# Hyena and pooling block on eight cores: another order of TensorE's work between the frequency blocks, four pooling result buffers, eight banks for the inverse

### What is the reference?

```python
h = rms_norm(x, g_norm)
proj = h @ w_in + b_in                    # x0|x1|v, hyena z, pool in, pool z, two gates
uc = centred_short_conv(hy_in, conv_w, conv_b)
x0, x1, v = split(uc)
v = bidir_long_conv(v * x1, k_fwd, k_bwd, hyena_d)     # rfft, product, irfft, n = 4096
out_h = (v * x0 * silu(hy_z)) @ w_hyena_out
y_p = multiscale_pool_mixer(pl_in, pool_w, pool_b, pool_scale) * silu(pl_z)
out_p = y_p @ w_pool_out
merged = gates[0] * out_h + gates[1] * out_p
out = rms_norm(x + merged @ w_out, g_final)            # x: (8, 2048, 1024) float32
```

### What does the change do?

TensorE's groups between the transforms get another order, and ScalarE's and VectorE's programs follow it. The four z groups of the first half move behind the first cosines and the first sines. The x0 groups of the second half are split around the third sines, and VectorE's `x0_conv(q, 1)` moves from behind the second frequency block to behind the third. The pooling results `pt` and `sz` have four buffers each in place of two; `sz` lies in the place of the x0 and z weights, so their load for the next block now waits for the last pooling product. The inverse uses banks 0 to 7 in place of 0 to 3 twice, and the x1 and v projection of the next block waits only for the first four products of the inverse. The load of `yp` is split in two.

```diff
         def pt(n):
-            return pt_sb[:, (n % 2) * 512:(n % 2 + 1) * 512]
+            return pt_sb[:, (n % 2) * 512:(n % 2 + 1) * 512] if n % 4 < 2 else arf(A_B + 12296 + 1024 * (n % 2), 512)
         def sz(k):
-            return arf(A_B + 12296 + 1024 * (k % 2), 512)
+            return PW[:, 1024 * (k % 4):1024 * (k % 4 + 1)].bitcast(F32)
...
-            e.dma_start(out=yp[:, 0:6, :], in_=yps_d.rearrange("j p t -> p j t")).then_inc(ld_yp, 16)
+            e.dma_start(out=yp[:, 2:6, :], in_=yps_d[2:6].rearrange("j p t -> p j t")).then_inc(ld_yp, 16)
+            e.wait_ge(p_yp, 32)
+            e.dma_start(out=yp[:, 0:2, :], in_=yps_d[0:2].rearrange("j p t -> p j t")).then_inc(ld_yp, 16)
...
             # time_filter, ch == 0
-                        e.wait_ge(p_sz, 8 * q)
-                        e.wait_ge(p_yp, 8 * q)
+                        e.wait_ge(i_yh, 8 * q)
             # u_proj, first group
-                            e.wait_ge(i_yh, 8 * q)
+                            e.wait_ge(i_yh, 8 * q - 4)
             # inverse
-                        if s >= 4:
-                            e.wait_ge(i_yh, n - 3)
+                        if s == 4 or s == 6:
+                            e.wait_ge(p_sz, 8 * q + 7 + (s == 6))
+                            e.wait_ge(p_pt, 8 * q + 7 + (s == 6))
...
-                        group(bank(s % 4), pairs).then_inc(i_y, 1)
+                        group(bank(s), pairs).then_inc(i_y, 1)
             # TensorE's order
                 u_transpose(q, 0)
-                z_proj(q, 0, range(2))
                 u_transpose(q, 1)
-                z_proj(q, 0, range(2, 4))
                 cosines(q, 0)
-                pool_in(q, range(0, 1))
+                z_proj(q, 0, range(3))
                 sines(q, 0)
-                pool_in(q, range(1, 5))
+                z_proj(q, 0, range(3, 4))
+                pool_in(q, range(1))
                 cosines(q, 1)
-                pool_in(q, range(5, 6))
+                pool_in(q, range(1, 4))
                 sines(q, 1)
-                x0_proj(q, 1, range(4))
+                pool_in(q, range(4, 6))
                 cosines(q, 2)
                 pool_in(q, range(6, 7))
+                x0_proj(q, 1, range(2))
                 sines(q, 2)
+                x0_proj(q, 1, range(2, 4))
+                cosines(q, 3)
                 pool_in(q, range(7, 8))
                 pool_band(q, range(0, 4))
-                cosines(q, 3)
+                sines(q, 3)
                 pool_band(q, range(4, 8))
-                sines(q, 3)
                 z_proj(q, 1, range(4))
             # pool_gate on ScalarE, twice
-                    if n >= 2:
-                        e.wait_ge(p_yp, n - 1)
+                    if n >= 4:
+                        e.wait_ge(p_yp, n - 3)
             # VectorE's order
+                    if fc == 3:
+                        pool_product(q, range(0, 1))
                     products(q, fc)
                     if fc < 3:
                         cos_level1(q, fc + 1)
                     else:
-                        pool_product(q, range(0, 1))
+                        pool_product(q, range(1, 2))
                     spectrum(q, fc)
-                    if fc == 3:
-                        pool_product(q, range(1, 2))
                     back(q, fc)
-                    if fc == 1:
+                    if fc == 2:
                         x0_conv(q, 1)
-                pool_product(q, range(2, 4))
-                gate_product(q, 1, range(0, 2))
-                pool_product(q, range(4, 6))
-                gate_product(q, 1, range(2, 4))
-                pool_product(q, range(6, 8))
+                pool_product(q, range(2, 8))
+                gate_product(q, 1, range(4))
             # loads of the next block
-                    e.wait_ge(z_mm, 8 * (q + 1))
-                    load_x(q + 1)
                     e.wait_ge(x_cv, 8 * (q + 1))
                     load_u(q + 1)
+                    e.wait_ge(p_yp, 8 * (q + 1))
+                    load_x(q + 1)
```

More of the change, by code:

```diff
@@ L545, in x0_proj @@
                     if cc == 1:
-                        e.wait_ge(p_ie, 8 * q + (5, 6, 3, 4)[r])
+                        e.wait_ge(p_ie, 8 * q + (5, 6, 7, 4)[r])
                     group(bank(4 + r), [(wx[:, 0, cc, j, :], hTr[:, j, r])
@@ L629, in pool_in @@
                         e.wait_ge(z_sl, n + 1)
-                    elif k < 6:
+                    elif k < 7:
                         e.wait_ge(p_ie, n - 3)
                     else:
-                        e.wait_ge(x_ev, 8 * q + 1 + k)
+                        e.wait_ge(x_ev, 8 * q + 8)
                     for i in range(2):
@@ L646, in pool_band @@
                         e.wait_ge(p_ie, 8 * (q + 1))
-                        e.wait_ge(x_ev, 8 * q + 6)
+                        e.wait_ge(x_ev, 8 * q + 8)
                     else:
@@ L752, in out_p @@
                 if n == 0:
-                    e.wait_ge(ld_yp, 16)
+                    e.wait_ge(ld_yp, 32)
                 if n >= 4:
@@ L957, in silu, with copy_c @@
                              scale=1.0).then_inc(z_sl, 1)
-            def copy_cu(q, fc):
+            def copy_c(q, fc):
                 n = 4 * q + fc
@@ L967, in copy_cu @@
                 e.activation(out=CP, in_=bank(1), func=AF.Copy).then_inc(cp_c, 1)
-            def copy_ck(q, fc):
-                n = 4 * q + fc
                 e.wait_ge(f_c, 3 * n + 3)
@@ L975, in copy_ck @@
                              func=AF.Copy).then_inc(kx_c, 1)
-            def copy_c(q, fc):
-                copy_cu(q, fc)
-                copy_ck(q, fc)
             def copy_s(q, fc):
@@ L1074, in act_program @@
                 u_copy(q, 1)
-                copy_cu(q, 0)
+                copy_c(q, 0)
                 silu(q, 0, 0)
                 silu(q, 0, 1)
-                copy_ck(q, 0)
                 silu(q, 0, 2)
+                copy_s(q, 0)
                 silu(q, 0, 3)
-                pool_in_copy(q, range(0, 1))
-                copy_s(q, 0)
-                pool_in_copy(q, range(1, 5))
+                pool_in_copy(q, range(1))
                 copy_c(q, 1)
-                pool_in_copy(q, range(5, 6))
+                pool_in_copy(q, range(1, 4))
                 copy_s(q, 1)
-                x_evac(q, 1, range(4))
-                x_center(q, 1)
+                pool_in_copy(q, range(4, 6))
                 copy_c(q, 2)
                 pool_in_copy(q, range(6, 7))
+                x_evac(q, 1, range(2))
                 copy_s(q, 2)
+                x_evac(q, 1, range(2, 4))
+                x_center(q, 1)
+                copy_c(q, 3)
                 pool_in_copy(q, range(7, 8))
                 pool_band_copy(q, range(0, 4))
-                copy_c(q, 3)
+                copy_s(q, 3)
                 pool_band_copy(q, range(4, 8))
-                copy_s(q, 3)
                 for r in range(4):
@@ L1371, in dve_program @@
                         e.wait_ge(x_gg, 8 * (q + 1))
-                    e.tensor_tensor(out=yhq[:, cc, ts], in0=bank(s % 4), in1=gg(cc)[:, ts], op=ALU.mult).then_inc(i_yh, 1)
+                    e.tensor_tensor(out=yhq[:, cc, ts], in0=bank(s), in1=gg(cc)[:, ts], op=ALU.mult).then_inc(i_yh, 1)
             for n in range(32):
```

### What did one profiled run look like?

The page is one execution under the profiler, slowest core; times in us unless marked ns, Lnnn a source line. Parts: engine busy times, 40 slices in busy tenths (PEclk is TensorE's granted clock), DMA queues, the critical chain, the costliest instruction groups (busy, mean ns, idle before and its releaser), DMA issues.

```text
span 1082.1 us, 15773 instructions; the slowest of 8 cores (1078.0 to 1082.1 us)
## 1 busy us (share of the span) xinstructions
PE 961.3 (89%) x5600; PEld 541.5 (50%) x5600; DVE 689.3 (64%) x771; ACT 448.2 (41%) x669; POOL 119.3 (11%) x136
## 2 busy tenths in 40 slices
PE   1487699799999888999968999988989999999997
PEld 0342277654458653447754446865434444444343
DVE  3867849994877997485999386799712211222276
ACT  2957554333763433575334376243321222211143
POOL 4528000010000000000001000000000001333200
PEclk9988899999999999999999999999999999999999
DMA  9800511266211237321128511105793407013086
GB/s 281 246 31 2 96 40 40 45 190 145 64 26 59 59 132 161 98 39 40 47 48 201 141 47 31 62 31 128 161 243 111 78 1 148 9 26 53 20 278 246
DMA packets 34357, 105.65 MB, mean 98 GB/s; under 512 B 3747, under 2 KB 5605, under 8 KB 31976
## 3 DMA queue, kind: packets, MB, share of 16 engines
q1 hardware_dynamic: 19790, 80.41, 22.9%
q0 software_dynamic: 12896, 23.60, 14.2%
q10 hardware_dynamic: 1594, 0.64, 0.3%
HBM read 110.92 MB, written 17.30 MB: 118 GB/s over the span
## 4 chain that ended last, share of the span: by engine, by line
PE 58%; DVE 25%; issue 9%; ACT 3%; DMA 3%; DVEq 0%; ACTq 0%; POOLq 0%; SPq 0%
PE ps L467 57%; DVE s_AR L1276 3%; DVE s_AR L1307 3%; DMA s_PW<-yps 2%; DVE s_AR L1299 2%; DVE s_AR L1267 1%; DVE s_AR L1289 1%; DVE s_AR L1269 1%; DVE s_AR L1268 1%; DVE s_AR L1287 1%; DVE s_AR L1201 1%; DVE s_AR L1266 1%; DVE s_AR L1298 1%; DMA s_PW<-zT 1%; ACT s_AR L834 1%
## 5 line engine op out<-in xcount | busy, mean ns | idle before, releaser
L467 PE MATMUL ps<-s_AR 128*128 128x256 bf16 (+1 forms) x2304 | 354.1, 312 | 29.0 <-DVE s_AR L1245 15.8
L467 PEld LDWEIGHTS ps<-s_AR 128*128 128x128 bf16 x2304 | 226.9, 99 | 145.3 <-issue 34.5
L467 PE MATMUL ps<-s_HT,s_AR 128*128 128x512 bf16 x1024 | 237.9, 385 | 15.5 <-ACT s_AR L904 8.0
L467 PE MATMUL ps<-s_HT,s_PW 128*128 128x512 bf16 x768 | 176.2, 383 | 9.8 <-ACT s_AR L1022 8.8
L467 PEld LDWEIGHTS ps<-s_HT,s_AR 128*128 128x128 bf16 x1024 | 101.2, 99 | 142.3 <-issue 26.6
L1201 DVE SCALAR_TENSOR_TENSOR s_AR<-s_AR,s_cw 128x1536 f32<-128x1536 f32 x96 | 123.7, 1330 | 17.6 <-ACT s_AR L915 12.3
L467 PEld LDWEIGHTS ps<-s_HT,s_PW 128*128 128x128 bf16 x768 | 75.0, 99 | 100.3 <-issue 16.3
L1378 DVE TENSOR_TENSOR s_AR<-ps,s_AR 128x512 bf16<-128x512 f32 x32 | 22.1, 692 | 95.4 <-PE ps L467 95.4
L1385 DVE TENSOR_TENSOR s_AR<-ps,s_AR 128x512 f32<-128x512 f32 x32 | 22.1, 691 | 88.5 <-PE ps L467 88.5
L1191 DVE TENSOR_TENSOR s_AR<-ps,s_AR 128x512 bf16<-128x512 f32 x64 | 41.6, 689 | 37.8 <-PE ps L467 37.2
L467 PE MATMUL ps<-s_PW,s_AR 128*128 128x512 bf16 x256 | 61.5, 386 | 3.9 <-DMA s_PW<-yps 3.9
(11 more groups left out here) (118 smaller groups left out, 1060.5 us busy)
## 6 DMA issues: line engine op xcount, KB each, us to landing
s_AR<-ftab SPq DMA_DIRECT2D x32, 512.0 KB, 3.5
s_AR<-itab SPq DMA_DIRECT2D x16, 1024.0 KB, 9.6
s_AR<-x SPq DMA_DIRECT2D x16, 512.0 KB, 18.9
s_PW<-w_in POOLq DMA_DIRECT2D x16, 512.0 KB, 7.4
s_PW<-x SPq DMA_DIRECT2D x16, 512.0 KB, 6.5
out<-s_PW SPq DMA_DIRECT2D x16, 512.0 KB, 4.6
s_AR<-w_in POOLq DMA_DIRECT2D x8, 512.0 KB, 17.8
yhs<-s_AR SPq DMA_DIRECT2D x4, 1024.0 KB, 6.3
```

The costliest lines, as they stand in the source:

```text
L467: last = e.matmul(out, lhsT=l, rhs=r, start=(start and i == 0), stop=(stop and i == len(pairs) - 1))
```

### What were the times without the change?

| | us |
|---|---|
| time before, median of 3 runs | 1082.97 (1081.96 to 1099.0) |
| profiled execution, its own time | 1083.66 |
| profiled execution, its span (slowest core) | 1082.1 |
| TensorE (PE) busy | 961.3 (89%) |
| VectorE (DVE) busy | 689.3 (64%) |
| ScalarE (ACT) busy | 448.2 (41%) |
| chain that ended last | PE 58%, DVE 25%, issue 9%, ACT 3%, DMA 3% |

### What was expected?

In each block's spectral part VectorE's chain was taken to set the pace, with the block's end TensorE's. Four blocks at 4.4 us plus 4.2 us, about 21 us, took 1083 to 1062 us, range 1051 to 1073 us.

### Did it help?

Change in run time: -0.98%.

| | before | after |
|---|---|---|
| time, median (us) | 1082.8 (1081.96 to 1099.0) | 1071.63 (1069.98 to 1074.21) |
| ratio to before | | 0.9902, 95% interval 0.9873 to 0.993 |
| profiled execution, its own time | 1083.66 | 1074.21 |
| its span (slowest core) | 1082.1 | 1072.7 |
| TensorE busy | 961.3 (89%) | 965.4 (90%) |

What follows compares the result with a forecast made beforehand.

Steps and rivals of the forecast that it cites:

- 4 x 4.4 + 4.2: Whole kernel: inverse about 4.4 us earlier in each of four blocks, plus 4.2 us of waits gone, about 21 us.
- The start of the cosines: First half of each block's spectral part: cosines start about 1.8 us earlier than 494.21 us, held by ScalarE's eight copies.
- The clock: Around the transposes ahead of the first cosines: TensorE's clock halved for several us, named only as a slower-side risk.
- strongest way to the slower side: Holes around transposes halve TensorE's clock, late first sines push VectorE past 602 us: about 1108 us; chance 0.04 slower by over 2%.
- The late first sines: Behind the first cosines: three z groups (5.4 us) replace one pooling group (1.9 us); first level-2 operation moves 508.18 to about 510.1 us.
- VectorE's chain and the end of the block: Third block: VectorE's 84.2 us chain loses about 2 us of waits, ending about 594.5 us; TensorE's pooling level, about 595.4 us.
- The end of the block: Pooling ahead of the inverse: gate wait (8.8 us in four blocks) and half-clock matmuls (about 1.9 us a block) go; inverse 4.4 us earlier.
- The next block's start: Start of the next block: with banks 0 to 3 free, no wait for the inverse's last products, 4.2 us in all.
- The first block: First of four column blocks: counted like the others, its inverse about 4.4 us earlier.

### Why was the prediction half right: the end of the block gained, the start of it gave back?

The main cause: the four pooling buffers and the eight banks of the inverse make the kernel faster; alone they brought it to 0.9911 of before (interval 0.988 to 0.9942), as much as the whole change with 0.9902. The move of the four z groups (z projections of the first half) behind the first cosines and sines works against them: with the z groups put back ahead of the cosines, the rest of the change took 1058.3 us, 0.9764 of before. The prediction was 1062 us, a gain of 21 us; the measured time was 1071.63 us, a gain of 11 us. The way was right, the size was double. (Its own sum, 4 x 4.4 + 4.2, is 21.8.)

A block divides at two marks: the end of VectorE's product u, which is transposed next, and the first level-2 operation, VectorE's first step that needs both transforms. Means of the second to fourth blocks on eight cores, in us:

| kernel | end of the block before to product u | to the first level-2 operation | to the end of the block | block |
|---|---|---|---|---|
| before | 49.2 | 18.9 | 105.4 | 173.4 |
| changed | 48.0 | 22.3 | 100.7 | 171.0 |
| buffers and banks alone | 48.0 | 18.9 | 103.1 | 170.0 |
| changed, z groups put back | 48.0 | 18.9 | 100.7 | 167.5 |
| changed, with matmuls that nobody reads in the two holes | 48.0 | 20.6 | 100.7 | 169.2 |
| changed, one z group ahead of the first sines | 48.0 | 19.2 | 101.5 | 168.6 |

**The start of the cosines, right.** It said that they would start about 1.8 us earlier, held by ScalarE's copies. Before, they started 4.9 us behind VectorE's product u (489.3 to 494.21 us), after 3.2 us (485.9 to 489.10 us).

**The clock, the step that failed most.** The prediction put the cosines at full clock and named the half clock around the transposes only as its strongest way to the slower side. It came in every block and on every core, for 6.8 us (once 10.2): the granted clock was 0.56 on average in the seven microseconds around the second transposes, 1.00 before, and the first 24 cosine matmuls took 4.53 us in place of 2.78. That is what the earlier start had won. With matmuls that nobody reads put into the two holes, the clock stayed at 1.00, a block took 169.2 us in place of about 171.0, and the kernel 0.9838 of before in place of 0.9902. The further consequence that it feared, an end of VectorE's chain so late that the time reaches 1108 us, did not come.

**The late first sines, right in kind, short in size.** It let the first level-2 operation come 1.9 us later. Measured from VectorE's product u, it came 3.4 us later (18.9 to 22.3 us); the half clock is the difference. With one z group there instead of three, the kernel took 0.982 of before.

**VectorE's chain and the end of the block, right in outcome, not in what sets it.** It let VectorE lose 2 us of small waits and end level with TensorE. From the first level-2 operation to the last spectrum row VectorE took 85.4 us, and 84.2 before: a pooling product moved ahead of the spectral products waited 1.0 us for ScalarE's gate. That was off the path: with the pooling products put back the blocks took the same 170.8 to 171.3 us. In the changed kernel VectorE's chain sets the pace only up to the end of the third of its four spectrum stages; 1.7 us later TensorE starts its last pooling and z groups and works 38 us without a wait to the end of the inverse. That third stage ends 60.0 us behind the first level-2 operation, against 64.6 us in the kernel before, since the centre-tap convolution now stands behind it: this is the part of the new order that pays, and the prediction had named it. With the z groups put back, and with the holes filled, it is the same 60.0 us, and the block ends the same 100.7 us behind that operation; what is lost or won ahead of it comes through whole.

**The end of the block, mis-sized.** The prediction took its third block of one core as typical, where a 3.0 us wait for the gate was followed by half-clock matmuls, which cost 1.7 us. Such a spell behind the gate stood in six of the 24 later blocks, those of 174.6 and 174.7 us; the other 18 took 172.9 to 173.4 us. From the first level-2 operation to the end of the block the change won 5.9 us in the third block of the prediction's core, and 4.3 us in a typical one; the prediction's figures come to 6.3 us (4.4 us, and the 1.9 us by which that operation was to come later).

**The next block's start, nearly right.** The wait for the last products of the inverse went from 4.2 to 1.1 us, where all 4.2 were counted.

**The first block, missed.** It was counted like the others. From VectorE's product u to the last product of the inverse it took 127.5 us before and 128.0 us after: the first level-2 operation came 26.9 us behind that product, not 22.3, which took all that the end of the block had gained.

**Behind the last block, not in the sum, and the luck of the number.** In the mean of the eight cores 4.6 of the 11.5 us gained lie in the output projections (294.6 to 290.0 us). TensorE's wait for the load of the pooling results was 3.0 to 4.3 us there before and 0 to 2.1 us after, with less half clock behind it. With the buffers and banks alone it was still 2.1 to 5.3 us; why the load comes in time after the whole change was not tested. The measured time lies at the upper end of the range, 1.4 us from its edge, and this gain, which the prediction did not name, may have kept it inside (on the cores of the two spans it was 1.5 us).

**What the prediction did not see: the parts need each other.** It added the terms of the order and of the buffers. With the new order and only two buffers, the kernel took 1112.02 us, known from a single execution: the last products stand behind VectorE's spectrum rows, TensorE waits 5.2 us a block for the gate, and runs at half clock for 6.8 us about the end of that wait. With four buffers the same order, z groups aside, shortens a block by 2.5 us (170.0 to 167.5 us).

### What carries over to other kernels?

Filler work moved from a stretch where an engine waits for a short while to one where it waits for longer is not free: the first stretch then has the hole, and behind the hole TensorE may run at half clock just where the critical chain starts. Size a filler by the earliest moment at which what follows could start (here ScalarE's copy, which the first sines wait for, ended 1.2 us behind the first cosines, and three groups of 1.7 us stood between), not by the idle time of the other engine. And price a row that is taken as typical on several cores and blocks, since a single one can hold a spell of half clock that the next one has not. Last, add up every stretch of the program: here 4.6 of the 11.5 us gained in the mean of the cores lay behind the last block.

### What did the runs show of the hardware?

Sixteen extra matmuls a block made the kernel faster (0.9838 against 0.9902 of before), since the granted clock then stayed at 1.00 in place of 0.56 around the transposes. The clock fell at the end of a wait of only 2.76 us and stayed down for 6.8 us, over 16 transposes of 128 columns and a second wait of 1.36 us. A wait of 3.0 us in the pooling groups of before was followed by half clock in six later blocks and not in five others, each of which had 3.4 us of half clock earlier in the block.
